# The second x tile's two halves move from GpSimd's to SyncE's DMA queue, each issued on the landing of a weight piece

## The diff under test

The two halves of x tile 1 are no longer issued by GpSimd between the weight pieces. SyncE issues them, the first when piece one of `w_in` has landed and the second when piece three has. What follows on SyncE's queue keeps its wait for `w_out`.

```diff
@@ gpsimd
             if i == 0:
                 p.wait_ge(x0_in[0], 16)
             load_win(i)
-            if i in (2, 3):
-                f = i - 2
-                h.dma_start(out=xt_(1)[:, 4 * f:4 * f + 4, :],
-                            in_=xt[1][:, 4 * f * TS[1]:(4 * f + 4) * TS[1]].rearrange("p (k n) -> p k n", k=4)).then_inc(x_in[1][f], 16)
         h.dma_start(out=wpl, in_=w_pool.rearrange("p (g n) -> p g n", g=4)).then_inc(wpl_in, 16)
@@ sync
-        for t in range(2, NT):
+        for t in range(1, NT):
             if t == 2:
                 s.wait_ge(wout_in[0], 16)
-            else:
+            elif t > 2:
                 s.wait_ge(x_in[t - 1][0], 16)
                 s.wait_ge(x_in[t - 1][1], 16)
             for f in range(2):
+                if t == 1:
+                    s.wait_ge(win_in[2 * f], 16)
                 h.dma_start(out=xt_(t)[:, 4 * f:4 * f + 4, :],
                             in_=xt[t][:, 4 * f * TS[t]:(4 * f + 4) * TS[t]].rearrange("p (k n) -> p k n", k=4)).then_inc(x_in[t][f], 16)
```

## What the kernel has to compute

```python
def _layer(x, p, conv_hist, pool_hist, start, g_mix, w_in, w_conv, w_pool, pool_scale, w_out, ...):
    h = _rms(x, g_mix)
    z = h @ w_in                          # (B, L, 2048), columns [B | C | v | u]
    bg, cg, v, u = ...                    # 512 columns each
    a, new_conv = _conv_mix(bg, cg, v, conv_hist, w_conv)          # bg * causal_dwconv3(cg * v)
    b, new_pool = _pool_mix(u, pool_hist, start, w_pool, pool_scale)  # trailing means, then a block-diagonal product
    x = x + jnp.concatenate([a, b], axis=-1) @ w_out
    f = jax.nn.relu(_rms(x, g_mlp) @ w_up)
    x = x + (f * f) @ w_down
    x = x + (p @ w_ple) * jax.nn.sigmoid(_rms(x, g_ple) @ w_ple_gate)
    return x, new_conv, new_pool          # and a final rms
```

## Baseline

| | |
|---|---|
| time, median of 3 runs | 741.65 us (741.45 to 741.89) |
| time of the profiled execution | 741.91 us |
| its span, slowest core (core 7) | 740.3 us |
| spans of the 8 cores | 736.1 to 740.3 us |
| TensorE (PE) busy | 702.9 us, 95% |
| VectorE / ScalarE / GpSimd busy | 494.2 / 261.6 / 198.1 us |
| chain that ended last: PE / DMA `arena<-w_in` / DMA `arena<-xt` | 84% / 3% / 1% |

### Its profile

The page is one execution under the profiler, slowest core; times in us unless marked ns, Lnnn a source line. Parts: engine busy times, 40 slices in busy tenths (PEclk is TensorE's granted clock), DMA queues, the critical chain, the costliest instruction groups (busy, mean ns, idle before and its releaser), DMA issues.

```text
span 740.3 us, 13380 instructions; the slowest of 8 cores (736.1 to 740.3 us)
## 1 busy us (share of the span) xinstructions
PE 702.9 (95%) x4424; PEld 439.0 (59%) x4424; DVE 494.2 (67%) x879; ACT 261.6 (35%) x473; POOL 198.1 (27%) x240
## 2 busy tenths in 40 slices
PE   4799999999999999999899999999999999999793
PEld 2355555555666666666566666666656666666452
DVE  3676686878844559647763798657754869455765
ACT  3536626431335541000543552000544540004573
POOL 4537452752006410001033300001022000012673
PEclk9999999999999999999999999999999999999897
DMA  8995100015519754869943499679963786846015
GB/s 167 215 178 196 64 1 1 2 22 97 115 20 165 145 103 78 154 128 150 170 79 58 73 175 213 116 130 156 167 118 60 139 164 114 140 73 93 1 52 178
DMA packets 23475, 82.77 MB, mean 112 GB/s; under 512 B 2192, under 2 KB 13968, under 8 KB 17008
## 3 DMA queue, kind: packets, MB, share of 16 engines
q0 software_dynamic: 12128, 66.34, 51.9%
q1 hardware_dynamic: 11280, 15.57, 6.6%
HBM read 137.95 MB, written 8.59 MB: 198 GB/s over the span
## 4 chain that ended last, share of the span: by engine, by line
PE 84%; DVE 5%; DMA 4%; ACT 3%; issue 2%; POOL 1%; DVEq 0%; SPq 0%; ACTq 0%; POOLq 0%
PE ps L388 28%; PE ps L428 27%; PE ps L344 14%; PE ps L369 8%; PE ps L446 5%; DMA arena<-w_in 3%; PE ps L378 2%; DVE arena L761 1%; PE ps L436 1%; DVE arena L566 1%; ACT arena L1175 1%; DVE arena L696 1%; DMA arena<-xt 1%; DVE arena L771 1%; ACT L1182 1%
## 5 line engine op out<-in xcount | busy, mean ns | idle before, releaser
L388 PE MATMUL ps<-arena 128*128 128x344 bf16 (+1 forms) x1536 | 232.1, 310 | 0.0
L428 PE MATMUL ps<-arena 128*128 128x344 bf16 (+1 forms) x1344 | 198.5, 310 | 0.1
L388 PEld LDWEIGHTS ps<-arena 128*128 128x128 bf16 x1536 | 150.1, 98 | 77.6 <-issue 2.1
L1235 ACT ACTIVATE arena<-arena 128x344 bf16<-128x344 f32 (+1 forms) x192 | 91.4, 489 | 265.0 <-DVE arena L696 264.5
L428 PEld LDWEIGHTS ps<-arena 128*128 128x128 bf16 x1344 | 131.2, 98 | 66.9 <-issue 1.3
L696 DVE TENSOR_SCALAR arena<-ps 128x344 f32<-128x344 f32 (+1 forms) x192 | 97.3, 516 | 65.4 <-ACT arena L1235 38.4
L344 PE MATMUL ps<-arena 128*128 128x416 bf16 (+1 forms) x640 | 123.7, 344 | 5.4 <-DMA arena<-w_in 5.4
L344 PEld LDWEIGHTS ps<-arena 128*128 128x128 bf16 x640 | 62.9, 99 | 59.6 <-issue 11.1
L754 DVE TENSOR_TENSOR arena<-arena,ps 128x344 f32<-128x344 f32 (+1 forms) x84 | 43.2, 514 | 61.5 <-PE ps L428 61.4
L1175 ACT ACTIVATE arena<-arena 128x1376 f32<-128x1376 f32 (+2 forms) x42 | 57.5, 1395 | 73.5 <-DVE arena L754 64.7
L446 PE MATMUL ps<-arena 128*128 128x344 bf16 (+1 forms) x384 | 68.5, 316 | 5.6 <-DVE arena L761 5.2
(11 more groups left out here) (78 smaller groups left out, 511.6 us busy)
## 6 DMA issues: line engine op xcount, KB each, us to landing
arena<-w_up POOLq DMA_DIRECT2D x24, 1024.0 KB, 9.7
arena<-w_down POOLq DMA_DIRECT2D x24, 1024.0 KB, 9.4
arena<-w_gate POOLq DMA_DIRECT2D x12, 512.0 KB, 12.7
arena<-xt SPq DMA_DIRECT2D x6, 832.0 KB, 7.7
yt<-arena SPq DMA_DIRECT2D x12, 344.0 KB, 3.2
arena<-w_in POOLq DMA_DIRECT2D x8, 512.0 KB, 20.5
yt<-arena SPq DMA_DIRECT2D x8, 352.0 KB, 12.7
arena<-w_out POOLq DMA_DIRECT2D x2, 1024.0 KB, 39.0
```

Of the source, the lines that this page charges most:

```text
L388: mm = h.matmul(ps[:, 0:MS[m]], lhsT=w[:, k, c % 4 * 128:c % 4 * 128 + 128], rhs=hm(m)[:, k, :], start=(k == 0), stop=(k == 7))
L428: mm = h.matmul(ps[:, 0:n], lhsT=w[:, k, :], rhs=f[:, k, :], start=(first and k == 0), stop=(k == 15), skip_group_check=not first)
L1235: h.activation(out=FB_(p, c % 2, half)[:, c // 2, :], in_=TMP[u % 6][:, 0:n], func=AF.Square).then_inc(f_done, 1)
```

## Timing with the edit

Run time went up by 2.6%.

The changed kernel takes 761.73 us (median) against 741.77 us for the kernel before: ratio 1.0264, 95% interval 1.0252 to 1.0276. It is slower by 20 us, and the 20 us lie in the first 62 us. All cores show it: their spans were 736.1 to 740.3 us and are now 755.5 to 759.5 us.

What follows compares the result with a forecast made beforehand. The prediction took GpSimd's norm chain, ending near 42 us, as the bound around the change: 2.7 us removed from weight waits, about 2.7 given back waiting for x, sum 0, so 741.5 us, range 740.0 to 743.0.

Steps and rivals of the forecast that it cites:

- the fourth and fifth weight pieces: Input weights in the first 42 us: landing earlier takes up to 2.7 us off, a little more for the fourth.
- TensorE would wait for x in place of weights: Before 42 us: TensorE waits for the second x tile instead, giving back about 2.7 us.
- the second tile's norm total: TensorE's next step after those products, at 42.09 us; the gain was not expected to reach past it.
- GpSimd's last norm addition near 42 us: Ends at 41.94 us, 0.15 us before TensorE's total of the second tile; its chain is not fed by late weights.
- the landing of the second half: Second x tile on SyncE's queue: 7.8 us, in time for 33.59 us if let go before 25.8 us.
- The way to slower that was named: Halves take DMA time from weight pieces two and three; norm chain slips 2.73 us, time 744.4 us; slower had 0.17.

## Looking back

### Why the prediction was wrong

**The main cause.** The two halves of the second x tile, 832 KB each, landed 19.6 and 29.3 us after their issue on SyncE's queue, and the second tile's first product waited 22.6 us for them. They were slow because SyncE's queue sends each row of 416 columns as a packet of its own, 1664 B, while GpSimd's queue beside it held the weights in larger packets (4.3 KB on average in the stretch counted here), and the DMA engines served about one packet of one queue for one of the other: 426 to 429 in 13 us. That left SyncE's queue 54 GB/s, where a load of the same rows had 322 GB/s with the other queue empty. The proof is the size of the packet, with bytes, queue and gates (SyncE's waits for weight pieces one and three before it issues a half) unchanged: with rows of 832 B the kernel took 768.2 us, 1.0333 of the kernel before; with 1664 B, which is the change itself, 761.7 us, 1.0264; with one run of 6656 B 744.0 us, 1.001 (1.000 to 1.002). A slowness of SyncE's queue by itself is ruled out: alone it moved 793 such packets in 4 us, and beside GpSimd's queue it followed that queue's pace, 153 packets to 151 in one stretch of 4 us and 84 to 87 in another.

The Trainium skill's page "DMA: Bandwidth & Descriptors", section "Queues, rings and completion order", says that each DMA engine goes round the queues that have work, a packet at a time, and the section "Issuing engines are not separate DMA queues" that starting a transfer from another engine saves only issue time. The trace agrees with both: with the first by the counts above, with the second by issues of 0.37 to 0.52 us on SyncE where GpSimd took 0.78 to 0.80. The Trainium skill's page also gives 9 to 17 descriptors as a typical turn. By that figure (an estimate) the 32 rows of a half on each of 16 engines would need 2 to 4 turns; the counts and the 19.6 us show about one row a turn, and the measurement decides.

**What was right.** The forecast said that the fourth and fifth weight pieces would land earlier and that this would not shorten the kernel. They did: the fifth piece's products began at 31.07 instead of 34.38 us, and TensorE's waits for weights fell from 5.4 to 2.3 us. It also said that TensorE would wait for x in place of weights. It did, but for 22.6 us where 2.7 were expected. And it said that the second tile's norm total is the step that the time hangs on: that total moved by 19.8 us, and the time by 20.0. The reason given for the total, GpSimd's last norm addition near 42 us, no longer held: the addition ended at 58.9 us, 3.0 us ahead of the total, which stood behind TensorE's own late products.

**The step that failed** is the landing of the second half. The forecast took 7.8 us for it, the median over all loads of x, and found it in time if the third weight piece let it go before 25.8 us. The condition held (it was issued at 23.4 us); the duration was 29.3 us. So the wait for x that was to give back 2.7 us gave back all that and 20 us more. The first half had no term in the forecast; on the same queue it landed at 36.0 us instead of 25.2, and the second had to stand behind it. Six of the twelve loads behind the median were issued from 50 us on, when GpSimd's queue had only its last 0.7 MB to write or nothing, and four were the first tile's, begun before that queue had any work. The only two loads that had flown among the weights were the two to be moved, and they flew in GpSimd's own queue, in its order. A duration from loads that had the DMA engines nearly to themselves was put into a stretch in which the engines were at 1.0 of their time in the kernel before. The row of its windows from 20 to 30 us, with the DMA share next to last:

```profile
20.00:30.00 10.00, 8.76 (x49) 4.53 (x47) 6.25 (x10) 5.76 (x10) 4.97 (x8) 1.00 1.01 248
```

**The way to slower that was named** had the right resource and the wrong loser. It let the halves take time from the weights, 2.7 us. On the chip the weights gained and the halves were starved. With the halves in packets of 6656 B the weights did lose, but little: the fifth piece's products began 0.8 us later than in the kernel before, and the kernel took 1.001 of its time.

**What the gates did.** With both gates taken away and the packets left short, the kernel took 747.6 us, 1.0056 of before: the halves then entered the engines right behind the first tile and landed by 24.7 and at 37.8 us. The late start is thus about 15 of the 20 us (the norm total came at 46.9 us instead of 61.9), but only because the transfer is slow: behind the same gates long packets cost nothing that matters. With only the second half on SyncE's queue, issued on the third piece, the kernel took 753.7 us, 1.0139 of before, so one half is slow by itself.

**What stays open.** No run had the weights early and x on time, so it is not shown whether the weight waits alone are worth anything. In the kernel before, the last norm addition ended at 41.94 us and TensorE's products at 41.96 us, so the trace gives the total two causes at once; that earlier weights would save little is an argument from it. Nor is it shown why the first packet of a half moved only about 4 us after its issue.

### What to carry to other kernels

Here a second DMA queue brought hardly any bandwidth, for the engines were already at 1.0 of their time: from 52 to 56 us GpSimd's queue still had 0.35 MB to write, against 0.38 before. It changed who was served. Before moving a load, compare the two queues' bytes per packet (page of the profile, list of queues): served one packet for one, the queue with rows of 1664 B moved 0.70 MB while the other moved 1.85 MB. Take a transfer's duration only from transfers that ran beside the same traffic, and leave a load that the order depends on inside the queue whose order you control.

### What the runs showed of the hardware

- GpSimd's queue sent a strided half of 512 rows of 1664 B in 192 packets, SyncE's in 528.
- While both queues had packets to move, the turns were one for one at every packet size: 426 of SyncE's to 429 of GpSimd's in 13 us at 1664 B, 432 to 437 at 832 B, 71 to 75 in 3 us at 6656 B.
- SyncE's queue moved 28 GB/s at 832 B and 54 GB/s at 1664 B beside the weight loads (0.36 and 0.70 MB in 13 us), 157 GB/s at 6656 B (0.47 MB in 3 us), and 322 GB/s at 1664 B when alone (1.29 MB in 4 us).
- Issued into busy engines, a half on SyncE's queue moved its first packet only about 4 us later: none from 16.3 to 20 us in the changed kernel, none from 22.5 to 26 us with one half alone on the queue.
- In the changed kernel TensorE did nothing from 34.15 to 56.71 us. Its granted clock was 0.50 from 40 to 60 us, the 1.2 GHz level, and the 16 matmuls after the pause took 5.37 us, 336 ns each, against 187 ns (6.00 us for 32) a little later.
